# Two transformer blocks in one launch: finer waits for turned heads, two modulation sums at another place, and two reorderings

### Which function is being tuned?

```python
def first_block(x, ...):                       # cut
    z = rms_norm(x, ln_mix_pre) @ w_in         # qa, ka, va, cq, ckv, k_rope, g_a, g_b
    y_a = merge_heads(oa) @ w_proj_a           # oa: differential attention, 8 heads of 128
    y_b = merge_heads(ob) @ w_proj_b           # ob: latent attention, 8 heads of 128
    merged = sigmoid(g_a) * y_a + sigmoid(g_b) * y_b
    x = x + rms_norm(merged @ w_o, ln_mix_post)
    h = rms_norm(x, ln_ffn_pre)
    f = (silu(h @ w_ffn_gate) * (h @ w_ffn_up)) @ w_ffn_down
    return x + rms_norm(f, ln_ffn_post)

def second_block(x, c, ...):                   # cut
    mod = silu(c) @ w_ada + b_ada              # 6 rows of 1024
    sh1, sc1, g1, sh2, sc2, g2 = split(mod, 6)
    u = rmsnorm(h, norm_mix_g) * (1 + sc1) + sh1
    rq, rk, rv, rg, dq, dkv, iq, ik, iw = split(u @ w_in)
    y_ret = (silu(rg) * group_norm(retention(rope(rq), rope(rk), rv))) @ w_ret_out
    dk, dv = split(rmsnorm(dkv, dsa_kv_norm_g) @ w_dsa_kv_up)
    # DSA: keys of each query chosen by sum_h relu(iq_h @ ik.T) * iw_h; logits get a bias by distance
    y_dsa = dsa_branch(dq, dk, dv, iq, ik, iw, rel_bias) @ w_dsa_out
    ga, gb = split(sigmoid(u @ w_gate + b_gate))
    h = h + g1 * ((ga * y_ret + gb * y_dsa) @ w_o)
    u2 = rmsnorm(h, norm_ffn_g) * (1 + sc2) + sh2
    h = h + g2 * hier_moe(u2, ...)
    return rmsnorm(h, norm_final_g)
```

### Which lines change?

PE no longer waits for the last of the turned pairs of `oa`, `ob`, `re` and `de` ahead of the whole product, but, in the product's first block, for each pair ahead of the unit that reads it. The modulation sums 6 and 7 (of 4 to 11) move from behind the wide product to the end of the FFN, into two banks of `lin`, with their copies on ACT. The squares of the FFN's rows are taken in one instruction instead of two (so POOL's norm job has no addition of halves). The tanh of the retention gates and the DVE work on them move from ahead of the indexer into it, one token half at `i` 2 and 3, the other at 5 and 6; the latent's copy on ACT therefore comes ahead of tanh. In the DSA loop, DVE's bias and maxima of a head come ahead of `fill`, and for the first head ahead of the low parts of `re.2` and `re.3`; ACT takes the first head's exps ahead of its `fill`. DVE's last `fill` of that loop comes behind the scaling of the last head.

```diff
-JOBS += [("ffn.0", D, EPS, 2, 1), ("ffn.1", D, EPS, 2, 1), ("u.0", D, EPS, 1, 1), ("u.1", D, EPS, 1, 1)]
+JOBS += [("ffn.0", D, EPS, 1, 1), ("ffn.1", D, EPS, 1, 1), ("u.0", D, EPS, 1, 1), ("u.1", D, EPS, 1, 1)]
...
-    order += [(f"ad{n}", "act") for n in range(6, 12)]
+    order += [(f"ad{n}", "act") for n in range(8, 12)]
...
# ScalarE
-            squares("ffn.0", y_bank[0])
+            squares("ffn.0", [lin[:, 2:4, :]])
...
-            squares("ffn.1", y_bank[1])
+            squares("ffn.1", [sco[:, 0:2, :]])
...
             rows_hi("u", 0)
+            for n in range(2):
+                act.wait_ge(early_summed, n + 1)
+                act.activation(mod[:, (6 + n) * W:(7 + n) * W], lin[:, n, :], ACT.Copy).then_inc(early_out, 1)
...
-            ada_out(6, 12)
-            for t in range(NT):
-                act.activation(gate2[:, t, 0:D], zz[:, t, RG:RG + D], ACT.Tanh, scale=0.5).then_inc(tanh_ready, 1)
+            ada_out(8, 12)
             turned_copy("lt", [(idk_t[:, 0:S], bank_of("lt")[:, 0:S], 1.0)])
...
+            def gate_rows(t):
+
+                if t:
+                    act.wait_ge(gated_half, t)
+                act.activation(tmp.rearrange("p a n -> p (a n)"), zz[:, t, RG:RG + D], ACT.Tanh, scale=0.5)\
+                   .then_inc(tanh_ready, 1)
+
             for i in range(HEADS):
...
                 fill(IDX_FILL[i])
+                if i in (2, 5):
+                    gate_rows((i - 2) // 3)
...
             for i in range(HEADS + 2):
                 if i == 0:
-                    for g in range(2):
+                    for g in range(4):
                         turned_hi(f"re.{g}", a_hi, 2 * g, 2)
+                    exps(2 * HEADS, 1)
                 fill(DSA_FILL[i])
                 if i == 0:
-                    for g in range(2, 4):
-                        turned_hi(f"re.{g}", a_hi, 2 * g, 2)
                     gate_tanh("gt3")
-                if i < HEADS:
+                elif i < HEADS:
                     exps(2 * HEADS + i, 1)
...
# VectorE
-            dve.wait_ge(tanh_ready, NT)
-            dve.wait_ge(pool_rows_in[1], 16)
-            for t in range(NT):
+            def gate_rows(t):
+
+                dve.wait_ge(tanh_ready, t + 1)
+                dve.wait_ge(pool_rows_in[1], 16)
                 g = zz[:, t, RG:RG + D]
-                step(dve.scalar_tensor_tensor(out=g, in0=gate2[:, t, 0:D], scalar=1.0, in1=g, op0=ALU.add,
-                                              op1=ALU.mult))
+                step(dve.scalar_tensor_tensor(out=g, in0=tmp.rearrange("p a n -> p (a n)"), scalar=1.0, in1=g,
+                                              op0=ALU.add, op1=ALU.mult))
+                dve.nop().then_inc(gated_half, 1)
                 step(dve.scalar_tensor_tensor(out=g, in0=g, scalar=0.5, in1=rows[:, 1, :], op0=ALU.mult,
                                               op1=ALU.mult))
...
                 fill(IDX_FILL[i])
+                if i in (3, 6):
+                    gate_rows((i - 3) // 3)
...
                 if i == 0:
                     for g in range(2):
                         turned_lo(f"re.{g}", a_hi, a_lo, 2 * g, 2)
-                fill(DSA_FILL[i])
-                if i == 0:
-                    for g in range(2, 4):
-                        turned_lo(f"re.{g}", a_hi, a_lo, 2 * g, 2)
                 if i < HEADS:
...
                     maxima(n, 1, probs[:, h, 0:1, :])
+                if i == 0:
+                    for g in range(2, 4):
+                        turned_lo(f"re.{g}", a_hi, a_lo, 2 * g, 2)
+                if i <= HEADS:
+                    fill(DSA_FILL[i])
...
+            fill(DSA_FILL[HEADS + 1])
             turned_lo("de.0", b_hi, b_lo, 0, 2)
...
# TensorE
+            pair_of = {"pa0": "oa", "pb0": "ob", "ro0": "re", "do0": "de"}
+
             def product_unit(name, part, shift=0, first=None, tokens=(0, 1)):
 
+                if name in pair_of:
+                    pairs_freed(f"{pair_of[name]}.{part}")
...
-            pairs_freed("oa.3")
...
-            pairs_freed("ob.3")
...
             ada_sums(4, 6)
+            for n in range(2):
+                pe.matmul(lin[:, n, :], ones[:, :].broadcast_to([P, P]), mod[:, (6 + n) * W:(7 + n) * W],
+                          start=True, stop=True).then_inc(early_summed, 1)
...
-            ada_sums(6, 12)
+            ada_sums(8, 12)
...
-                if i == 1:
-                    pairs_freed("re.3")
...
-            pairs_freed("de.1")
```

More of the change, by code:

```diff
@@ L521, in two_blocks @@
         shift_out = sem("shift_and_scale_copied")
+        early_summed = sem("early_rows_summed")
+        early_out = sem("early_rows_copied")
+        gated_half = sem("retention_gates_begun")
         tables_in = sem("tables_landed")
@@ L1072, in squares @@
                 for a, src in enumerate(sources):
-                    n = src.shape[-1]
                     if sq_at[0]:
@@ L1076, in squares @@
                     sq_at[0] += 1
-                    act.activation(act_junk[:, 0:n], src, ACT.Square, accum_out=ss(name, a)).then_inc(sq_act, 1)
+                    junk = act_junk[:, 0:int(np.prod(src.shape[1:]))]
+                    if len(src.shape) == 3:
+                        junk = junk.rearrange("p (a n) -> p a n", a=src.shape[1])
+                    act.activation(junk, src, ACT.Square, accum_out=ss(name, a)).then_inc(sq_act, 1)
             def exps(n, comps):
@@ L1649, in weighted @@
                     if name is not None:
-                        dve.wait_ge(sq_act, jobs[f"{name}.{t}"][5] - 1 + n)
+                        dve.wait_ge(sq_act, jobs[f"{name}.{t}"][5] + min(0, n + 1 - jobs[f"{name}.{t}"][4]))
                     step.mark(dve.tensor_tensor(xn[:, t, n * W:(n + 1) * W], banks[n], gain[:, n * W:(n + 1) * W],
@@ L1918, in _ @@
                    .then_inc(lat_ready, 1)
-            dve.wait_ge(tanh_ready, NT)
-            dve.wait_ge(pool_rows_in[1], 16)
-            for t in range(NT):
+            def gate_rows(t):
+                dve.wait_ge(tanh_ready, t + 1)
+                dve.wait_ge(pool_rows_in[1], 16)
                 g = zz[:, t, RG:RG + D]
-                step(dve.scalar_tensor_tensor(out=g, in0=gate2[:, t, 0:D], scalar=1.0, in1=g, op0=ALU.add,
-                                              op1=ALU.mult))
+                step(dve.scalar_tensor_tensor(out=g, in0=tmp.rearrange("p a n -> p (a n)"), scalar=1.0, in1=g,
+                                              op0=ALU.add, op1=ALU.mult))
+                dve.nop().then_inc(gated_half, 1)
                 step(dve.scalar_tensor_tensor(out=g, in0=g, scalar=0.5, in1=rows[:, 1, :], op0=ALU.mult,
                                               op1=ALU.mult))
-            dve.nop().then_inc(rows_used, 1)
+                if t == 1:
+                    dve.nop().then_inc(rows_used, 1)
             for i in range(HEADS):
```

### What does the profiler show before the change?

How to read it: one execution, slowest core, us unless ns; L and a number is a source line. 1 busy time by engine, 2 the same in 40 slices (tenths; PEclk the granted TensorE clock), 3 DMA queues, 4 the chain that set the end, 5 groups by cost and what they waited for, 6 DMA issues and landing times. The chain is left out here.

```text
span 1032.9 us, 12835 instructions
## 1 busy us (share of the span) xinstructions
PE 954.0 (92%) x4396; PEld 762.0 (74%) x4396; DVE 671.4 (65%) x918; ACT 520.5 (50%) x809; POOL 245.2 (24%) x230
## 2 busy tenths in 40 slices
PE   4999899989898999999979998997989989999995
PEld 3888686767776788888768885685767777878774
DVE  4866567834566578787665444797657575687783
ACT  3655566654344634444454456444434344575661
POOL 3693136599311111110029000023100100000001
PEclk9999899989999999999989999998999789999998
DMA  8665746555445889998627654353235084797861
GB/s 269 188 193 149 247 118 202 167 161 165 155 135 160 285 282 302 315 315 290 203 65 211 199 187 135 115 160 102 83 107 184 1 284 151 238 362 267 287 243 41
DMA packets 116148, 199.45 MB, mean 193 GB/s; under 512 B 6361, under 2 KB 63761, under 8 KB 115841
## 3 DMA queue, kind: packets, MB, share of 16 engines
q1 hardware_dynamic: 110192, 177.00, 52.9%
q0 software_dynamic: 5904, 21.78, 6.5%
HBM read 197.70 MB, written 2.62 MB: 194 GB/s over the span
## 5 line engine op out<-in xcount | busy, mean ns | idle before, releaser
L1458 DVE TENSOR_TENSOR w_lo<-raw,w_hi 128x1024 fp32r<-128x1024 f32 x220 | 282.7, 1296 | 157.9 <-ACT w_hi L969 155.3
L2283 PE MATMUL lin<-w_hi,a_hi 128*128 128x512 f32 (+2 forms) x760 | 303.5, 399 | 19.8 <-DVE w_lo L1458 6.5
L969 ACT ACTIVATE w_hi<-raw 128x1024 fp32r<-128x1024 f32 x220 | 229.8, 1058 | 131.5 <-PE lin L2285 124.4
L2285 PE MATMUL lin<-w_hi,a_lo 128*128 128x512 f32 (+2 forms) x760 | 295.8, 389 | 0.0
L2284 PE MATMUL lin<-w_lo,a_hi 128*128 128x512 f32 (+2 forms) x736 | 286.4, 389 | 0.0
L2283 PEld LDWEIGHTS lin<-w_hi,a_hi 128*128 128x128 f32 x760 | 145.0, 191 | 58.0 <-issue 16.4
L2285 PEld LDWEIGHTS lin<-w_hi,a_lo 128*128 128x128 f32 x760 | 144.7, 190 | 29.9
L2284 PEld LDWEIGHTS lin<-w_lo,a_hi 128*128 128x128 f32 x736 | 140.6, 191 | 25.9
L842 POOL TENSOR_SCALAR stat<-stat 128x2 f32<-128x2 f32 (+1 forms) x31 | 9.8, 315 | 456.4 <-ACT idk_t L1077 399.6
L2384 PE MATMUL turn<-cst,arena 128*128 128x128 f32 (+1 forms) x264 | 44.9, 317 | 27.8 <-DMA cst<-in_constants_dram 7.9
L2384 PEld LDWEIGHTS turn<-cst,arena 128*128 128x128 f32 (+1 forms) x264 | 33.7, 158 | 40.6 <-DMA cst<-in_constants_dram 7.9
(11 more groups left out here) (399 smaller groups left out, 1574.7 us busy)
## 6 DMA issues: line engine op xcount, KB each, us to landing
raw<-in_w_in_dram SPq DMA_DIRECT2D x76, 512.0 KB, 4.4
arena<-in_w_ada_dram POOLq DMA_DIRECT2D x32, 512.0 KB, 6.2
raw<-in_w_ffn_gate_dram SPq DMA_DIRECT2D x22, 512.0 KB, 5.2
raw<-in_w_ffn_up_dram SPq DMA_DIRECT2D x22, 512.0 KB, 6.2
raw<-in_w_ffn_down_dram SPq DMA_DIRECT2D x22, 512.0 KB, 4.5
rows<-in_w_ada_dram SPq DMA_DIRECT2D x16, 512.0 KB, 4.3
raw<-in_w_o_dram SPq DMA_DIRECT2D x16, 512.0 KB, 3.9
raw<-in_w_gate_dram SPq DMA_DIRECT2D x16, 512.0 KB, 4.0
```

The source lines that it names most:

```text
L969: act.activation(w_hi[:, s, :], raw[:, s, :], ACT.Copy).then_inc(hi_ready, 1)
L1458: dve.tensor_tensor(w_lo[:, s, :], raw[:, s, :], w_hi[:, s, :].bitcast(F32), ALU.subtract)\
L2283: pe.matmul(dst, l_hi, r_hi, start=start, stop=False)
L2285: return pe.matmul(dst, l_lo, r_hi, start=False, stop=stop)
```

### How long did it take before?

| | before |
|---|---|
| median of 3 runs | 1032.32 us (1032.16 to 1034.96) |
| profiled execution, its own time | 1034.59 us |
| its span | 1032.9 us |
| PE busy | 954.0 us, 92% |
| DVE busy | 671.4 us, 65% |
| ACT busy | 520.5 us, 50% |
| POOL busy | 245.2 us, 24% |
| mean granted clock of PE | 0.967 |

### Did it help?

Change in run time: -0.33%.

The changed kernel takes 1031.49 us (median) against 1034.45 us for the kernel before, measured beside it: ratio 0.9967, 95% interval [0.9953, 0.9981]. By that ratio it is 0.33%, or 3.4 us, faster (the two medians differ by 2.96 us); 7.1 us had been forecast, with 1021.0 to 1029.5 us as the range. The forecast stood on 1032.32 us, a median of three runs, and the kernel before took 2.1 us more here, so what follows compares differences. The spans of the two profiled executions, 1032.9 us and 1028.7 us, differ by 4.2 us.

The account below looks back on a forecast made before the run. It took PE, busy for 92% of the span, to set the time through its gaps, and DVE to bound the retention. Savings of 1.4 + 2.5 + 1.5 + 0.5 + 1.2, or 7.1 us, gave 1025.2 us, range 1021.0 to 1029.5.

Parts of the forecast that it names:

- the DSA part: Waits at `re` and `de` in the DSA stage: 2.5 and 1.5 us saved.
- The wait ahead of `ro0`: At `re`, the whole 4.24 us wait goes, but PE stands again ahead of the second turn of probabilities: 2.5 us saved.
- `do0`: At `de`, PE's 1.64 us wait for the last low part: 1.5 us saved, with the last head scaled ahead of `fill`.
- The end of the latent attention: At `ob`, a wait per pair lets the first unit start at once: about 1.4 us saved.
- The FFN's end: Two sums fall into a 4.03 us gap; shorter squares and norm bring `u` some 0.5 us sooner.
- Sums and latent's copy: Behind the wide product, four fewer matmuls save 1.84 us; about 1.8 of the latent's 2.52 us wait goes: 3.6 us.
- The gate rows in the indexer: Four DVE operations, 4.9 us, move into the indexer; about 2 us fit its gaps, some 2.4 us go back.

### Why was the prediction wrong: the DSA terms?

The forecast was 7.1 us faster: 1.4 at the end of the latent attention, 2.5 and 1.5 in the DSA stage, 0.5 at the FFN's end, 1.2 net from the sums, the latent's copy and the gates. Measured were 3.4 us, ratio 0.9967 [0.9953, 0.9981]. The direction was right, the size was not. **The main cause: the DSA part, 4.0 of the 7.1 us, gave nothing, as its wait moved to the next step of the same loop instead of going away: of the 10.14 us for which PE stood still in the DSA stage, 9.78 are left. That stage took 65.56, 67.43 and 69.25 us in three kernels with its old form, and 66.57 to 67.44 us in four with the new one. Put alone on the kernel before, it made it 0.18% slower (ratio 1.0018 [1.0004, 1.0032]); put back to its old form in the changed kernel, it left ratio 0.9975 [0.9959, 0.9991], against 0.9967 with it.** The forecast without it, 3.1 us, is close to the measured 3.4, but that is in part luck: in the traces 1.70 us of the gain stand in the stretch from `oa` to `ob`, for which nothing had been forecast and in which only PE's busy time fell (granted clock 0.94, then 1.00), and the DSA stage took 1.59 us back.

- **The wait ahead of `ro0` (forecast: 2.5 us saved).** This step failed. The forecast had seen that PE would wait again ahead of the second head's turn of probabilities, but with 2.5 of the 4.24 us counted as saved it left only some 1.7 us for that. The 4.24 us went, and the wait ahead of that turn grew from 0.99 to 4.09 us, so PE stands still only 1.15 us less up to there. That this part of the loop became 3.01 us shorter, near the 2.5 of the forecast, is luck: the other 1.86 us are busy time of the same matmuls, which no longer ran slowly behind the old wait. They came back: the matmuls behind the new wait come every 0.43 us, at 1.2 GHz, as those behind the old one did, and a second slow stretch follows at 724 us, behind gaps of only 0.89 and 0.19 us. The rest of the loop, whose matmuls are the same, grew from 34.25 to 38.51 us, 0.43 of that by waits, and its granted clock fell from 1.00 to 0.90. (In two other kernels that have this loop as it was before the change, the same stretch took 35.77 and 35.76 us at 0.95, so part of this growth is a high clock in the one profile of the kernel before.) The forecast counted the slow matmuls neither where they were saved nor where they came back: it took them for up to 3 us of spread. The Trainium skill, "TensorE: Matmul & The Clock Gate", section "Part 1: The HAM clock gate (the "warmup" mystery)", says that a hardware block sets PE's clock by how busy PE has been recently; the trace agrees in that the matmuls right behind either wait are 0.43 us apart and those ahead of it 0.23.
- **What holds the second turn.** DVE has two weight splits (2.36 us) and the last gate's evacuation (1.28 us) ahead of the second head's bias. ACT waits for that evacuation, then takes the gate's tanh (1.06 us) and rounds a weight unit (1.04 us) ahead of the second head's exps, for which PE waits. With the second head's work put ahead of splits, evacuation and tanh, the wait fell to 0.99 us, but the next step, the weighing of the first head, then waited 3.98 us for ACT's copy behind that tanh, and the kernel's ratio was 0.9974 [0.9956, 0.9993]. So the reading that the second head's place alone costs the 4 us was wrong too; in all three orders PE met the chain of splits, evacuation and tanh, ahead of `ro0` (4.24 us), of the second turn (4.09) or of the weighing (3.98). The Trainium skill, "PSUM — Partial Sum Buffer", section "Engine vs sequencer instructions", says that the queues of ScalarE and VectorE are strictly first in, first out; the trace agrees, as the second head's scores were done by 707.6 us in the changed kernel and its bias began at 709.98, right behind the evacuation from 708.78.
- **`do0` (forecast: 1.5 us).** This step failed as well. The last head is scaled sooner, and PE's gap ahead of its turn fell from 1.15 to 0.67 us. But the split (1.23 us) and `ro1`'s evacuation (1.28 us), which moved behind that scaling, now stand on DVE ahead of the low part that `do0` waits for (the evacuation ends at 753.9 us, the low part starts at 753.85, `do0` at 754.64), and PE's wait ahead of `do0` grew from 1.64 to 2.01 us. From the turn of `de` to the start of the product behind `do0` it was 17.67 us before and 18.01 after. The forecast had put these two operations at nothing.
- **The end of the latent attention (forecast: 1.4 us).** Right: PE stands still 1.40 us less in the stretch with it, which fell from 29.19 to 27.52 us, and was 27.55 us in the kernel that had this wait and the sums alone.
- **The FFN's end (forecast: 0.5 us).** The gap ahead of the turns of `u` fell from 4.03 to 2.10 us, but the two sums take its place, and the FFN's stretch gave 0.22 us. A term of this size can't be read here: in three other kernels the same stretch took between 323.14 and 324.91 us, with and without the sums.
- **Sums and latent's copy (forecast: 3.6 us).** Right: 9.79 us became 6.10, 1.81 by the two sums and 1.88 by the copy. With tanh not ahead of the copy, the turns behind it also ran at the full clock (0.81 before, 1.00 after) and took 1.09 us less, which was not forecast.
- **The gate rows in the indexer (forecast: 2.4 us back).** Right in kind, a little small: indexer and retention grew by 0.64 and 2.51 us, 3.15 together. With tanh and the gate rows back ahead of the indexer, the two stretches are 22.09 and 46.71 us again, and the ratio is 0.9984 [0.9966, 1.0001]. So moving the gates earned in the latent about what it lost in the indexer and the retention.

What stays open is the clock. With the finer waits for `oa` and `ob` and the moved sums alone on the kernel before, the savings of 1.64 and 1.81 us are there in the trace, but the time was unchanged (ratio 1.0002 [0.9981, 1.0022]), at a mean granted clock of 0.9649 against 0.9693 beside it. By the estimate of span times clock this costs 4.6 us, more than the savings. All other parts without these two left it unchanged as well (ratio 1.0012 [0.9991, 1.0033]). Part of the lower clock lies in the retention, where PE's instructions and waits are those of the kernel before and the clock was 0.96 instead of 1.00; no run here shows what set it there. So the whole change's 3.4 us is known as a measured number, and its parts are known as stretches of the trace, but the time of a part by itself is known only within that effect.

### What carries over to other kernels?

A wait that is removed from a stage bound by another engine's chain can turn up at the next step that meets that chain, as it did here at two steps in turn: follow the chain from the removed wait to the end of the stage, and count the saving there and not where the wait was. Count the slow matmuls behind a gap with the gap, both where it goes and where it comes back. To tell a wait from the clock, compare the time for which PE stands still in a stretch (its length less its busy time) beside the length: in the DSA stage it was 10.12 to 10.14 us in three kernels whose lengths spread by 3.7 us. It isn't free of the clock either, as slow matmuls ahead of a wait shorten the wait (3.23 us instead of 4.09 in one kernel here). And where savings are some tenths of a per cent, compare the mean granted clock of the runs beside their times, as parts that each save time by their stretches need not save it in sum.

### What was not expected of the hardware?

The mean granted clock differed between kernels that are nearly the same, from 0.9649 (0.963 to 0.968 over the twelve runs of one) to 0.9695 (0.966 to 0.976 over 35 runs of the kernel before); as a time that is up to 4.8 us of some 1033 by the estimate of span times clock, more than the whole change brought. The stretch from `oa` to `ob`, of the same PE instructions, took 59.74 us at a clock of 0.94 in the kernel before and 58.04 at 1.00 in the changed one. In the kernel with the finer waits and the moved sums alone the clock fell in the retention at 661.3 us, between matmuls, with no gap of PE over 0.67 us in the retention up to then; before, with the same instructions, it did not fall there.
